# Blocks of the feed-forward input turned by transposing DMAs instead of TensorE and ScalarE (hybrid attention layer, 8 cores)

## Chip, cores and metric

One Trainium2 chip (trn2), 8 NeuronCores, one program on all of them. Each core takes half of the 128-token blocks of one of the four sequences; nothing is exchanged between cores. The time of a kernel is the device time of its slowest core, in microseconds.

## What is computed

One layer of a streaming encoder, BATCH 4, SEQ 4096, D_MODEL 2048, float32 in and out. Attention (eight MLA heads and eight FoX heads) comes first; the change lies behind it, in this part of the reference:

```python
def rms_norm(x, g):
    xf = x.astype(jnp.float32)
    y = xf * lax.rsqrt(jnp.mean(xf * xf, axis=-1, keepdims=True) + EPS)
    return y.astype(x.dtype) * g
...
    mixed = jnp.concatenate([rms_norm(o_mla, g_out_mla[l]), rms_norm(o_fox, g_out_fox[l])], axis=-1)
    x = x + mixed @ w_out[l]

    # ---- SwiGLU channel mixer ----
    h2 = rms_norm(x, g_ffn_norm[l])
    x = x + (jax.nn.silu(h2 @ w_gate[l]) * (h2 @ w_up[l])) @ w_down[l]

return rms_norm(x, g_final_norm)
```

`w_out` is 2048 x 2048, `w_gate` and `w_up` 2048 x 5632, `w_down` 5632 x 2048.

## The kernel before

Every engine runs a program of its own, written out by hand from common lists of steps; semaphores stand between them (class `Signal`), and a `Stream` leaves out waits that an earlier wait on the same engine covers. All instructions are issued from the short helper methods of `Stream`, so the profile shows the helper's line: L88 a matmul, L91 a TensorE transpose, L94 an activation, L97 a ScalarE copy, L103 a tensor_tensor, L109 a scalar_tensor_tensor, L121 a DMA, L82 a wait. SBUF is one tensor `arena` and PSUM one tensor `bank` with eight banks of 512 float32 columns.

The stages are the input projections, the attention heads, then the list made by `mixer_schedule` (L516): the output projection, the feed-forward part in two token groups (`tg` 0 and 1), and the final norm. A core has sixteen blocks j of 128 tokens.

*Output projection (step `mix`).* For block j, four column parts `ct` of 512 and two halves of the heads, eight matmuls of 512 columns each: 64 matmuls a block, eight banks. Blocks 0 to 3 come in another order, halves first; from block 4 on all 64 of one block stand together. VectorE adds each bank, scaled, onto the residual `x1[j % 8]` (L1575); the last of the eight is the signal `res`. The operand `OTp`, the attention output of two blocks, has two buffers and is loaded from the scratch tensor `OTS` (the profile's s_ots).

*Normalise (step `hn`).* ScalarE squares the block with a running sum (L1262), then Ln and Exp of the sum; VectorE writes the normalised block in bf16 to `hn2[j % 2]`, 128 x 2048, two buffers (L1582). It first waits until the block before the last in the same buffer has been read.

*Turn (step `tr`).* Gates and ups want the block with its 2048 features on the partitions. TensorE transposes 16 pieces of 128 x 128 into two banks (L1101 to L1109), ScalarE copies each bank into `h2T` (L1267 to L1274). In the list, the turn of block j - 2 stands behind the matmuls of block j and its `hn`; those of blocks 0 and 1 behind block 3; those of 14 and 15 behind the second gate and up pair of the feed-forward part (L570). All steps that need banks take them in turn, one after another (`one`, L521).

*`h2T`* is two halves `tt` of [128, 16, 512], four blocks each. Blocks 0 to 7 fill it first, are stored to the scratch `H2S` (the profile's s_h), and come back for `tg` 1; blocks 8 to 15 take their place and serve `tg` 0. So the first gates and ups, with `tt` = 0, want blocks 8 to 11, and those with `tt` = 1 blocks 12 to 15. With `tg` 0 the first two column groups c are done for `tt` = 0 (four groups of 16 matmuls), then for `tt` = 1.

*SyncE's queue* (L1880 to L1894), one iteration for each block j: wait for `res` of j; store `x1` to `X1S` (the profile's s_x; j < 8); in odd j wait for the matmuls of j and load `OTp` for blocks j + 3 and j + 4, two halves of 512 KB; for j = 1 to 8 wait for the store of block j - 1 and for its `hn`, then load the input of block j + 7 into the same buffer (`x_load`, 1 MB); at j = 6 and 10 wait for the copies of block j - 3 and store a half of `h2T`, 2 MB. GpSimd's queue loads the weights: gate and up of c = 1 early, of c = 0 behind block 13, and the next behind block 15.

Of the kernel before, what the change touches and what calls it, by code (L numbers as in the profile page):

```python
# [70 lines left out]
class Stream:  # L71
# [45 lines left out]
    def memset(self, ap, v):  # L117
        return self if self.e is None else self.e.memset(ap, v)

    def dma_start(self, out, in_):  # L120
        return self if self.e is None else self.e.dma_start(out=out, in_=in_)  # L121


def blk_n(m, ty):
# [391 lines left out]
def mixer_schedule():  # L516


    plan, held, number, turn = [], {}, [0], [0]

    def one():  # L521
        b = turn[0] % 8
        turn[0] += 1
        before = held.get(b)
        held[b] = number[0]
        number[0] += 1
        return b, held[b], before

    def put(kind, **kw):
        plan.append(dict(kind=kind, **kw))  # L530

    def mix(j, ct, half, last):
        put("mix", j=j, ct=ct, half=half, first=half == 1, last=last, use=one())

    def transposes(j):
        put("tr", j=j, uses=[one(), one()])

    for j in range(4):
        for ct in range(4):
            mix(j, ct, 1, False)  # L540
            if j == 0 and ct == 3:
                put("last")
    for jj in (0, 2):
        for ct in range(4):
            for j in (jj, jj + 1):
                mix(j, ct, 0, ct == 3)
        if jj == 0:
            put("hn", j=0)
            put("hn", j=1)
    for j in (2, 3):  # L550
        transposes(j - 2)
        put("hn", j=j)
    for j in range(4, 16):
        for ct in range(4):
            for half in (1, 0):
                mix(j, ct, half, half == 0 and ct == 3)
        put("hn", j=j)
        transposes(j - 2)
    for tg in range(2):
        head = 2 if tg == 0 else 4  # L560
        units = [[(c, 0)] for c in range(head)] + [[(c, 1)] for c in range(head)]
        units += [[(c, 0), (c, 1)] for c in range(head, NCH - 2)] + [[(c, tt)] for tt in range(2) for c in (NCH - 2, NCH - 1)]
        n = 0
        for ui, unit in enumerate(units):
            for c, tt in unit:
                put("gate", tg=tg, c=c, tt=tt, n=n, use=one())
                n += 1
            for k, (c, tt) in enumerate(unit):
                put("up", tg=tg, c=c, tt=tt, n=n - len(unit) + k, use=one())
            if tg == 0 and ui == 1:  # L570
                transposes(14)
                transposes(15)
            if tg == 1 and ui == 1:
                put("rs", tg=0)
            if tg == 1 and 2 <= ui < 6:
                put("fin", tg=0, i=2 * ui - 4)
                put("fin", tg=0, i=2 * ui - 3)
        for ct in range(4):
            uses = [one() for i in range(8)]
            if tg == 1 and ct == 3:  # L580
                for i in range(8):
                    put("downi", tg=tg, ct=ct, i=i, uses=uses)
                    put("fin", tg=tg, i=i)
            else:
                for gr in range(11):
                    put("down", tg=tg, ct=ct, gr=gr, uses=uses)
    return plan
# [23 lines left out]
def build_program():  # L611
# [70 lines left out]
    with contextlib.ExitStack() as es:  # L682
# [4 lines left out]
        def bf_bank(i):  # L687
            return banks[i].bitcast(BF16).rearrange("p (a b) -> p a b", a=8)
# [18 lines left out]
        def sigs(name, n):  # L707
            return [sig("%s%d" % (name, i)) for i in range(n)]


        identf, identb = at(0, [128], F32), at(512, [128], BF16)
# [71 lines left out]
        gffn, hn2 = at(72960, [D], F32), (at(44032, [D], BF16), at(81152, [D], BF16))  # L783
        x1 = [at(85248, [D], F32)] + [at(113920 + i * 8192, [D], F32) for i in range(7)]
        h2T = at(171264, [2, 16, 512], BF16)
# [9 lines left out]
        pe_in, pe_at, pe_up, pe_ff = sig("pe_in"), sig("pe_at"), sig("pe_up"), sig("pe_ff")  # L795
        ac_in, ac_at, ac_ff = sig("ac_in"), sig("ac_at"), sig("ac_ff")
        dv_in, dv_at, dv_ff, po_at = sig("dv_in"), sig("dv_at"), sig("dv_ff"), sig("po_at")
# [10 lines left out]
        s_cq = sig("s_cq")  # L808
        l_cq, s_stg, s_vs2, s_OT = sig("l_cq"), sigs("s_stg", 2), sigs("s_vs2", 4), sig("s_OT")
        l_gff, l_gfi, l_x1, l_h2 = sig("l_gff"), sig("l_gfi"), sigs("l_x1_", 8), sigs("l_h2_", 2)  # L810
        s_h2 = sigs("s_h2_", 2)

        l_OTp = [sigs("l_OT%d_" % i, 2) for i in range(2)]
        l_wo = [l_wfk[2 * ct:2 * ct + 2] for ct in range(4)]
# [3 lines left out]
        for d in IN:  # L818
            for i, n in enumerate(d.get("uses", ())):
                both, kind = (ac_in, dv_in), d["kind"]  # L820
# [13 lines left out]
        MIX_READER = {}  # L834
        for d in MIX:
            if d["kind"] in ("mix", "up"):
                MIX_READER[d["use"][1]] = dv_ff
            elif d["kind"] == "gate":
                MIX_READER[d["use"][1]] = ac_ff
            elif d["kind"] in ("tr", "down", "downi"):  # L840
                for use in d["uses"]:
                    MIX_READER[use[1]] = ac_ff if d["kind"] == "tr" else dv_ff
        LAST_LATENT = max(d["use"] for d in ATT if d["kind"] in ("v", "kn", "qn", "qp"))
        LAST_QUERY = SIDE_OF["fq", 7, 0]
        LAST_TR = [d for d in ATT if d["kind"] == "tr" and d["u"]["hi"] == 15 and d["u"]["g"] < 2]
# [32 lines left out]
        def pe_program(pe):  # L878
# [197 lines left out]
            def mix_bank(use):  # L1076
                if use[2] is not None:
                    pe.wait_ge(*MIX_READER[use[2]].at(("bank", use[2])))
                return banks[use[0]]

            for d in MIX:
# [4 lines left out]
                elif kind == "mix":  # L1086
# [11 lines left out]
                        m.then_inc(*pe_ff.up(("mix", j, ct, half), ("mixed", j)))  # L1098
                    else:
                        m.then_inc(*pe_ff.up(("mix", j, ct, half)))  # L1100
                elif kind == "tr":  # L1101
                    j = d["j"]
                    pe.wait_ge(*dv_ff.at(("hn", j)))
                    for half in range(2):
                        mix_bank(d["uses"][half])
                        for kq in range(8):
                            k = half * 8 + kq
                            m = pe.transpose(bf_bank(d["uses"][half][0])[:, kq, :], hn2[j % 2][:, k * 128:(k + 1) * 128], identb)
                        m.then_inc(*pe_ff.up(("tr", j, half)))  # L1109
                elif kind in ("gate", "up"):  # L1110
                    tg, c, tt = d["tg"], d["c"], d["tt"]
                    w, landed = (wg, l_wg) if kind == "gate" else (wu, l_wu)
                    s = weight_slot(tg, c)
                    if tg == 0:
                        pe.wait_ge(*ac_ff.at(("h2T", 8 + tt * 4 + 3)))
                    else:
                        pe.wait_ge(*l_h2[tt].at("h2"))
                    b = mix_bank(d["use"])
# [27 lines left out]
        def act_program(ac):  # L1146
# [109 lines left out]
            for d in MIX:  # L1256
                kind, tg = d["kind"], d.get("tg")
                if kind == "hn":
# [5 lines left out]
                    ac.activation(out=lnr2[:, j:j + 1], in_=ss2[:, j:j + 1], func=AF.Ln, bias=epsb, scale=1.0 / D).then_inc(*ac_ff.up(("ln2", j)))  # L1264
                    ac.wait_ge(*ac_ff.at(("ln2", j)))
                    ac.activation(out=rs2[:, j:j + 1], in_=lnr2[:, j:j + 1], func=AF.Exp, scale=-0.5).then_inc(*ac_ff.up(("rs2", j)))
                elif kind == "tr":  # L1267
                    j = d["j"]
                    i = j % 8
                    if j >= 8:  # L1270
                        ac.wait_ge(*s_h2[i // 4].at("h2"))
                    for half in range(2):
                        ac.wait_ge(*pe_ff.at(("tr", j, half)))
                        ac.copy(h2T[:, i // 4, half * 8:(half + 1) * 8, i % 4 * 128:(i % 4 + 1) * 128], bf_bank(d["uses"][half][0])).then_inc(*ac_ff.up(("h2T", j), ("bank", d["uses"][half][1])))  # L1274
                elif kind == "gate":
                    c, tt, n = d["c"], d["tt"], d["n"]
                    if n >= 2:
# [21 lines left out]
        def dve_program(dv):  # L1299
# [262 lines left out]
            for d in MIX:  # L1562
# [13 lines left out]
                elif kind == "hn":  # L1576
# [1 line left out]
                    dv.wait_ge(*ac_ff.at(("rs2", j)))  # L1578
                    dv.wait_ge(*l_gff.at("g"))
                    if j >= 2:  # L1580
                        dv.wait_ge(*pe_ff.at(("tr", j - 2, 1)))
                    dv.scalar_tensor_tensor(hn2[j % 2], x1[j % 8], rs2[:, j:j + 1], gffn, ALU.mult, ALU.mult).then_inc(*dv_ff.up(("hn", j)))  # L1582
                elif kind == "up":
                    c, tt, n = d["c"], d["tt"], d["n"]
# [173 lines left out]
        def sp_program(sp):  # L1758
# [58 lines left out]
            def OT_load(p, half):  # L1817
                sp.dma_start(OTp[p % 2][:, half * 8:(half + 1) * 8], OTS[(p + 4) % 8][:, half * 8:(half + 1) * 8]).then_inc(*l_OTp[p % 2][half].landed(p))
# [6 lines left out]
            def x_load(j):  # L1825
                a = (8 + j) % 16
                sp.dma_start(x1[j % 8], x_own[a * 128:(a + 1) * 128, :]).then_inc(*l_x1[j % 8].landed(("x", j)))
# [49 lines left out]
            x_load(6)  # L1877
            sp.wait_ge(*s_OT.last())
            x_load(7)
            for j in range(16):  # L1880
                sp.wait_ge(*dv_ff.at(("res", j)))
                if j < 8:
                    sp.dma_start(X1S[j], x1[j]).then_inc(*l_x1[j].landed(("x1s", j)))
                if j % 2 == 1 and j < 13:
                    sp.wait_ge(*pe_ff.at(("mixed", j)))
                    OT_load((j + 3) // 2, 1)
                    OT_load((j + 3) // 2, 0)
                if 1 <= j < 9:
                    sp.wait_ge(*l_x1[j - 1].at(("x1s", j - 1)))
                    sp.wait_ge(*dv_ff.at(("hn", j - 1)))  # L1890
                    x_load(j + 7)
                if j in (6, 10):
                    sp.wait_ge(*ac_ff.at(("h2T", j - 3)))
                    sp.dma_start(H2S[j // 8], h2T[:, j // 8]).then_inc(*s_h2[j // 8].landed("h2"))  # L1894
            sp.wait_ge(*pe_ff.at(("group", 0, 3, 1)))
            sp.dma_start(gfin[0], g_fin.partition_broadcast(128)).then_inc(*l_gfi.landed(0))
            for tt in range(2):
# [131 lines left out]
```

## Time and profile before

| | |
|---|---|
| median of 2 runs | 3904.02 us (3899.98 to 3908.06) |
| profiled execution | 3688.19 us |
| its span (slowest core) | 3686.5 us; the eight cores 3681.8 to 3686.5 |
| granted TensorE clock, mean | 0.994 to 0.995 on all cores |
| TensorE busy | 97% of the span |
| output projection | about 1616 to 1850 us of the span |
| first gates | from 1850.5 us |

The profiled execution is the shorter one; rows below are all from it, and times in rows are microseconds from its span's start unless marked ns.

### The profile page before, as it was taken

The numbers are of one execution on the slowest core, as the hardware profiler recorded it, in microseconds if no ns is written. First come the engines' busy times: TensorE is split into PE (matmuls) and PEld (weight loads), VectorE is DVE, ScalarE is ACT, GpSimd is POOL, SyncE is SP. The second block draws the span as 40 slices with busy tenths as digits, with TensorE's granted clock in tenths as the row PEclk, the third lists the DMA queues.
The fourth block names the chain that finished last, engine by engine and source line by source line (L and its number), as shares of the span: only waits on it lengthen the run. The fifth ranks groups of instructions, "written<-read, shape, count | busy, mean of one in ns | idle before, by whom it ended". The sixth has DMA issues, their size and how long they took to land.

```text
span 3686.5 us, 55209 instructions; the slowest of 8 cores (3681.8 to 3686.5 us)
## 1 busy us (share of the span) xinstructions
PE 3586.3 (97%) x21221; PEld 1849.1 (50%) x21221; DVE 1055.3 (29%) x2455; ACT 1035.2 (28%) x1633; POOL 188.3 (5%) x343
## 2 busy tenths in 40 slices
PE   6999999999989999999999999999999999999999
PEld 2555555565655666654444444444444444444444
DVE  3333323566755444435510100100003100100003
ACT  2222221578776665633210000000001000000001
POOL 0000001000010000000000000010010000001000
PEclk9999999999999999999999999999999999999999
DMA  8534335244261511267144444455287544446542
GB/s 200 130 96 116 100 90 116 77 106 101 69 148 50 104 42 48 41 174 250 61 73 76 75 79 75 75 93 90 35 151 229 101 79 75 76 73 110 87 79 103
DMA packets 181902, 364.35 MB, mean 99 GB/s; under 512 B 72112, under 2 KB 110000, under 8 KB 171728
## 3 DMA queue, kind: packets, MB, share of 16 engines
q0 software_dynamic: 46560, 177.66, 28.2%
q1 hardware_dynamic: 125872, 149.62, 13.4%
q10 hardware_dynamic: 9216, 33.56, 3.1%
q8 instruction: 176, 2.88, 0.3%
q14 instruction: 78, 0.64, 0.1%
HBM read 455.90 MB, written 73.47 MB: 144 GB/s over the span
## 4 chain that ended last, share of the span: by engine, by line
PE 94%; DMA 2%; DVE 2%; issue 1%; ACT 1%; DVEq 0%; SPq 0%; ACTq 0%; POOLq 0%
PE bank L88 93%; DVE arena L109 1%; PE bank L91 1%; DMA arena<-xT 1%; ACT arena L94 0%; DVE arena L100 0%; DMA arena<-s_ots 0%; DVE arena L103 0%; DVE bank L103 0%; DMA arena<-x_own 0%; DMA arena<-w_fk 0%; DMA s_ktf<-arena 0%; DMA s_ots<-arena 0%; ACT arena L97 0%; DVEq L82 0%
## 5 line engine op out<-in xcount | busy, mean ns | idle before, releaser
L88 PE MATMUL bank<-arena 128*128 128x512 bf16 (+4 forms) x20708 | 3566.9, 334 | 85.4 <-ACT arena L94 18.4
L88 PEld LDWEIGHTS bank<-arena 128*128 128x128 bf16 x20708 | 1820.9, 98 | 1813.5 <-issue 140.7
L94 ACT ACTIVATE arena<-bank 128x1024 bf16<-128x1024 f32 (+1 forms) x496 | 391.5, 790 | 1259.1 <-PE bank L88 1257.7
L94 ACT ACTIVATE arena<-arena 128x512 bf16<-128x512 f32 (+6 forms) x266 | 196.7, 742 | 1049.0 <-DVE arena L103 622.5
L94 ACT ACTIVATE arena<-bank,arena 128x512 bf16<-128x512 f32 (+4 forms) x712 | 384.1, 634 | 291.5 <-PE bank L88 256.9
L103 DVE TENSOR_TENSOR arena<-arena,bank 128x512 bf16<-128x512 f32 x176 | 121.1, 688 | 1076.3 <-PE bank L88 1076.3
L103 DVE TENSOR_TENSOR arena<-bank,arena 128x258 f32<-128x258 f32 (+3 forms) x252 | 143.3, 587 | 690.3 <-PE bank L88 648.4
L109 DVE SCALAR_TENSOR_TENSOR arena<-arena 128x128 bf16<-128x128 f32 (+5 forms) x583 | 248.9, 484 | 63.0 <-ACT arena L94 53.5
L109 DVE SCALAR_TENSOR_TENSOR arena<-bank,arena 128x512 f32<-128x512 f32 (+1 forms) x192 | 137.6, 729 | 139.1 <-PE bank L88 119.6
L100 DVE COPY arena<-bank 128x258 f32<-128x258 f32 (+4 forms) x187 | 81.1, 455 | 204.9 <-PE bank L88 153.9
L103 DVE TENSOR_TENSOR bank<-bank,arena 128x512 f32<-128x512 f32 (+3 forms) x256 | 115.6, 493 | 58.3 <-PE bank L88 57.0
L121 POOL DMA_DIRECT2D arena<-w_gate x88 | 46.5, 529 | 897.3 <-PE bank L88 653.1
L106 DVE TENSOR_SCALAR arena<-bank,arena 128x344 bf16<-128x344 f32 x64 | 25.7, 401 | 183.7 <-PE bank L88 172.2
L100 DVE CAST arena<-bank 128x512 bf16<-128x512 f32 x88 | 59.7, 688 | 63.2 <-PE bank L88 63.1
L106 DVE TENSOR_SCALAR arena<-arena 128x512 bf16<-128x512 f32 (+1 forms) x135 | 60.4, 489 | 43.3 <-DMA arena<-xT 42.6
L121 POOL DMA_DIRECT2D arena<-w_up x88 | 46.6, 530 | 489.3 <-PE bank L88 489.3
L121 POOL DMA_DIRECT2D arena<-w_down x88 | 46.6, 540 | 468.8 <-PE bank L88 452.6
L103 DVE TENSOR_TENSOR arena<-arena 128x4 f32<-128x4 f32 (+9 forms) x151 | 56.9, 382 | 35.2 <-ACT arena L94 21.4
L91 PE MATMUL bank<-arena 128*128 128x128 bf16 (+1 forms) x513 | 41.4, 219 | 6.8 <-DVE arena L109 6.3
L91 PEld LDWEIGHTS bank<-arena 128*128 128x128 bf16 (+1 forms) x513 | 32.6, 98 | 15.4 <-issue 9.3
L106 DVE TENSOR_SCALAR arena<-bank 128x512 bf16<-128x512 f32 x32 | 22.0, 691 | 59.9 <-PE bank L88 59.3
L97 ACT COPY arena<-bank 128x1024 bf16<-128x1024 bf16 x32 | 30.5, 1009 | 12.9 <-PE bank L91 12.9
(32 smaller groups left out, 131.7 us busy)
## 6 DMA issues: line engine op xcount, KB each, us to landing
arena<-w_gate POOLq DMA_DIRECT2D x88, 512.0 KB, 5.1
arena<-w_up POOLq DMA_DIRECT2D x88, 512.0 KB, 5.1
arena<-w_down POOLq DMA_DIRECT2D x88, 512.0 KB, 5.3
arena<-xT ACTq DMA_DIRECT2D x64, 512.0 KB, 4.1
arena<-x_own SPq DMA_DIRECT2D x16, 1024.0 KB, 13.2
out<-arena SPq DMA_DIRECT2D x15, 1024.0 KB, 4.0
s_ktf<-arena SPq DMA_DIRECT2D x64, 128.0 KB, 2.0
s_vf<-arena SPq DMA_DIRECT2D x32, 256.0 KB, 2.0
```

Of the source, the lines that this page charges most:

```text
L88: return self if self.e is None else self.e.matmul(out, lhsT=lhsT, rhs=rhs, start=start, stop=stop)
L91: return self if self.e is None else self.e.transpose(out=out, in_=in_, identity=identity)
L94: return self if self.e is None else self.e.activation(**kw)
L97: return self if self.e is None else self.e.copy(out=out, in_=in_)
L100: return self if self.e is None else self.e.tensor_copy(out=out, in_=in_)
L103: return self if self.e is None else self.e.tensor_tensor(out=out, in0=in0, in1=in1, op=op)
L106: return self if self.e is None else self.e.tensor_scalar(out=out, in0=in0, scalar1=scalar1, scalar2=scalar2, op0=op0, **kw)
L109: return self if self.e is None else self.e.scalar_tensor_tensor(out=out, in0=in0, scalar=scalar, in1=in1, op0=op0, op1=op1, **kw)
L121: return self if self.e is None else self.e.dma_start(out=out, in_=in_)
```

## The change

The 16 transposes and two copies of a block, with their two banks, are taken out of the list. SyncE turns the block in one DMA with the transpose flag, from `hn2` in SBUF to `h2T` in SBUF. It issues the turn of block j - 1 in iteration j of its loop, between the OT loads and the load of the next input, after a wait for `hn` of j - 1 (and from block 8 on for the store of that half of `h2T`); block 15's comes behind the loop. VectorE's `hn` of j now waits until the turn of j - 2 has landed, the gates of `tg` 0 until the turns of their half have, and the two stores of `h2T` are issued in iterations 5 and 8, after a wait for the turns of blocks 2 and 3, or 6 and 7.

```diff
-    def dma_start(self, out, in_):
-        return self if self.e is None else self.e.dma_start(out=out, in_=in_)
+    def dma_start(self, out, in_, **kw):
+        return self if self.e is None else self.e.dma_start(out=out, in_=in_, **kw)
...
-    def transposes(j):
-        put("tr", j=j, uses=[one(), one()])
-
...
     for j in (2, 3):
-        transposes(j - 2)
         put("hn", j=j)
...
         put("hn", j=j)
-        transposes(j - 2)
...
-            if tg == 0 and ui == 1:
-                transposes(14)
-                transposes(15)
...
-                elif kind == "tr":
-                    j = d["j"]
-                    pe.wait_ge(*dv_ff.at(("hn", j)))
-                    for half in range(2):
-                        mix_bank(d["uses"][half])
-                        for kq in range(8):
-                            k = half * 8 + kq
-                            m = pe.transpose(bf_bank(d["uses"][half][0])[:, kq, :], hn2[j % 2][:, k * 128:(k + 1) * 128], identb)
-                        m.then_inc(*pe_ff.up(("tr", j, half)))
...
                     if tg == 0:
-                        pe.wait_ge(*ac_ff.at(("h2T", 8 + tt * 4 + 3)))
+                        for j in (8 + tt * 4 + 2, 8 + tt * 4 + 3):
+                            pe.wait_ge(*l_turn[j % 2].at(j))
...
-                elif kind == "tr":
-                    j = d["j"]
-                    i = j % 8
-                    if j >= 8:
-                        ac.wait_ge(*s_h2[i // 4].at("h2"))
-                    for half in range(2):
-                        ac.wait_ge(*pe_ff.at(("tr", j, half)))
-                        ac.copy(h2T[:, i // 4, half * 8:(half + 1) * 8, i % 4 * 128:(i % 4 + 1) * 128], bf_bank(d["uses"][half][0])).then_inc(*ac_ff.up(("h2T", j), ("bank", d["uses"][half][1])))
...
                     if j >= 2:
-                        dv.wait_ge(*pe_ff.at(("tr", j - 2, 1)))
+                        dv.wait_ge(*l_turn[j % 2].at(j - 2))
...
+            def turn(j):
+                i = j % 8
+                sp.wait_ge(*dv_ff.at(("hn", j)))
+                if j >= 8:
+                    sp.wait_ge(*s_h2[i // 4].at("h2"))
+                sp.dma_start(h2T[:, i // 4, :, i % 4 * 128:(i % 4 + 1) * 128], hn2[j % 2].rearrange("t (k d) -> t k d", k=16), transpose=True).then_inc(*l_turn[j % 2].landed(j))
+
             for j in range(16):
...
+                if j >= 1:
+                    turn(j - 1)
                 if 1 <= j < 9:
                     sp.wait_ge(*l_x1[j - 1].at(("x1s", j - 1)))
-                    sp.wait_ge(*dv_ff.at(("hn", j - 1)))
                     x_load(j + 7)
-                if j in (6, 10):
-                    sp.wait_ge(*ac_ff.at(("h2T", j - 3)))
+                if j in (5, 8):
+                    for k in ((2, 3) if j == 5 else (6, 7)):
+                        sp.wait_ge(*l_turn[k % 2].at(k))
                     sp.dma_start(H2S[j // 8], h2T[:, j // 8]).then_inc(*s_h2[j // 8].landed("h2"))
+            turn(15)
```

## Rows read from the trace of the kernel before

**Rows 1.** The page's chain that ended last: shares of the span.

```profile
PE 94%; DMA 2%; DVE 2%; issue 1%; ACT 1%; DVEq 0%; SPq 0%; ACTq 0%; POOLq 0%
```

**Rows 2.** The chain in order of time, 1600 to 1900 us: start, us, what.

```profile
1619.56 13.30 DMA arena<-x_own
...
1657.90 15.84 DMA arena<-s_ots
...
1673.88 13.97 PE bank L88 x64
1687.86 0.89 PE bank L91 x16
...
1849.63 0.89 PE bank L91 x16
1850.52 13.81 PE bank L88 x64
1864.34 1.35 PE bank L91 x24
...
1868.78 31.24 PE bank L88 x144
```

**Rows 3.** Groups by line and form, 1600 to 1900 us (columns as on the page).

```profile
L97 ACT COPY arena<-bank 128x1024 bf16<-128x1024 bf16 x32 | 30.5, 1009 | 12.9 <-PE bank L91 12.9
L91 PE MATMUL bank<-arena 128*128 128x128 bf16 x268 | 17.6, 219 | 0.0
```

**Rows 4.** DMA view, 1346 to 1353 and 1386 to 1398 us: queue packets, MB, share; issues.

```profile
q1 hardware_dynamic: 1040, 0.52, 26.2%
...
s_ots<-arena SPq DMA_DIRECT2D x1, 512.0 KB, 4.2
...
q1 hardware_dynamic: 4160, 1.05, 41.2%
```

**Rows 5.** SyncE's waits, 1650 to 1850 us, and its DMA issues in order of time.

```profile
SPq L82 <- DVE arena L109: 163.1, 15, 14.7
...
1661.47 0.33 SPq L121 DMA_DIRECT2D arena<-x_own  x1
1669.54 0.32 SPq L121 DMA_DIRECT2D s_x<-arena  x1
1669.96 0.64 SPq L121 DMA_DIRECT2D arena<-x_own  x1
...
1671.71 1.85 SPq L121 DMA_DIRECT2D arena<-s_ots  x2
```

**Rows 6.** Stretches: us, busy of each engine, PEclk, DMA share, GB/s.

```profile
1634.00:1648.00 14.00, 14.00 (x58) 6.02 (x58) 8.93 (x14) 0.00 (x0) 0.00 (x0) 0.88 1.02 338
...
1661.00:1690.00 29.00, 27.21 (x163) 13.74 (x161) 18.24 (x19) 9.81 (x14) 0.00 (x0) 1.00 1.01 293
1690.00:1750.00 60.00, 60.00 (x327) 29.12 (x325) 32.71 (x36) 18.55 (x27) 0.00 (x0) 1.00 0.66 231
1750.00:1854.00 104.00, 104.00 (x566) 50.57 (x565) 57.69 (x64) 31.25 (x45) 2.11 (x4) 1.00 0.21 62
```

**Rows 7.** Issues at 1669.54, 1669.96 and 1671.71 us, with us to landing.

```profile
s_x<-arena SPq DMA_DIRECT2D x1, 1024.0 KB, 13.0
...
arena<-x_own SPq DMA_DIRECT2D x1, 1024.0 KB, 15.7
...
arena<-s_ots SPq DMA_DIRECT2D x2, 512.0 KB, 19.0
```

**Rows 8.** VectorE in order of time: start, us, instructions, idle before.

```profile
1680.58 2.35 DVE L109 SCALAR_TENSOR_TENSOR arena<-arena 128x2048 bf16<-128x2048 f32 x1 [2.51 <-ACT arena L94]
1682.85 6.14 DVE L109 SCALAR_TENSOR_TENSOR arena<-bank,arena 128x512 f32<-128x512 f32 x8
```

**Rows 9.** VectorE in order of time at the end of block 15.

```profile
1849.80 0.75 DVE L109 SCALAR_TENSOR_TENSOR arena<-bank,arena 128x512 f32<-128x512 f32 x1 [1.04 <-PE bank L88]
...
1853.56 2.35 DVE L109 SCALAR_TENSOR_TENSOR arena<-arena 128x2048 bf16<-128x2048 f32 x1 [3.00 <-ACT arena L94]
```

More of the change, by code:

```diff
@@ L810, in build_program @@
         l_gff, l_gfi, l_x1, l_h2 = sig("l_gff"), sig("l_gfi"), sigs("l_x1_", 8), sigs("l_h2_", 2)
-        s_h2 = sigs("s_h2_", 2)
+        s_h2, l_turn = sigs("s_h2_", 2), sigs("l_turn", 2)
         l_OTp = [sigs("l_OT%d_" % i, 2) for i in range(2)]
@@ L839, in build_program @@
                 MIX_READER[d["use"][1]] = ac_ff
-            elif d["kind"] in ("tr", "down", "downi"):
+            elif d["kind"] in ("down", "downi"):
                 for use in d["uses"]:
-                    MIX_READER[use[1]] = ac_ff if d["kind"] == "tr" else dv_ff
+                    MIX_READER[use[1]] = dv_ff
         LAST_LATENT = max(d["use"] for d in ATT if d["kind"] in ("v", "kn", "qn", "qp"))
```

## Prediction

> **What bounds the kernel now.** I read the chain of waits first: it is TensorE for 94% of the span [rows 1]. So an edit pays what it takes off TensorE's own queue, or the waits that end there. Then the chain in the stage that the diff touches, the output projection (sixteen blocks of 128 tokens, j = 0 to 15) and the first gates [rows 2]. From 1673.88 us on it is a strict alternation: 13.81 us of 64 matmuls of one block, then 0.89 us of 16 transposes, and so on up to the transposes at 1849.63; after them 13.81 us of the four first gate and up groups (tt = 0), and only then something else: TensorE turns blocks 14 and 15, ScalarE copies them, and the next gate starts at 1868.78. Ahead of 1673.88 it is different: TensorE waits for the OT load that was issued at 1657.90. The table of instruction groups [rows 3] shows the two forms at stake: 268 transposes and 32 copies of 1.009 us. The copies are no link of the chain except at its end, and the 16 transposes of a block cost 0.89 us in the chain, 56 ns each.
>
> **What the change removes.** Transposes of blocks 2 to 13: twelve pieces of 0.89 us in the chain, 1687.86 to 1849.63, 12 x 0.89 = 10.68 us. Transposes of blocks 14 and 15 with ScalarE's copies behind them: 1868.78 - 1864.34 = 4.44 us. Those of blocks 0 and 1 are worth nothing: they lie in front of block 4, which starts when the OT load lands, and that load is issued ahead of every turn. Sum 15.12 us. More than that can't go: what is left in the stretch is the 13.81 us per 64 matmuls, 216 ns each, and the OT load. ScalarE's 32 x 1.009 = 32.3 us go too, beside TensorE and so for nothing, the last ones excepted, which are in the 4.44.
>
> **What it adds.** Sixteen transfers of 512 KB ("turns") on SyncE's queue. No row of this kernel shows a transposing DMA, so two prices have to be bounded: what a turn takes of the 16 DMA engines (R), and what it takes from issue to landing when the engines are free (T).
>
> Nearest rows by size [rows 4]: a quiet 512 KB store in 512-byte rows has 1040 packets at 26.2% of 16 engines over 7 us, 29.3 engine-us, 28 ns a packet, R = 1.83 us, and landed after 4.2 us, so 2.4 us are fixed. Nearest row by shape, as each source row of a 128 x 128 piece is 256 bytes: four loads in 256-byte rows have 4160 packets at 41.2% over 12 us, 79 engine-us, 19 ns a packet. A turn has 128 x 16 = 2048 such rows: 2048 x 19 / 16 = 2.4 us = R, and T = 2.4 + 2.4 = 4.8 us. I take these, the row of the same piece size. Low end: the 512-byte row, R 1.8, T 4.2. High end: a turn also writes columns, and if the writes go in pieces of 32 bytes (16 tokens of 2 bytes) there are 512 KB / 32 = 16384 of them; at the flat 19 ns R = 19.5 us, on the line through the two rows (28 ns at 512 bytes, 19 at 256, so about 11 at 32) R = 11.2 us.
>
> The row for TensorE is 56 ns a transpose in a stream [rows 2]. The Trainium skill (VectorE: DVE Perf Modes, The three transpose paths) puts a 128 x 128 bf16 transpose at 390 ns on TensorE and 1309 ns through the DMA crossbar, and so speaks against this change: sixteen one after another are 20.9 us a block, longer than its 13.81 us of matmuls, and by that estimate the profiled time would be some 217 us longer (reckoned as in rival A). The trace disagrees with the first of its two figures by a factor of seven, 56 ns in a stream and 219 ns for one from start to end [rows 3]; if the second shrinks alike in a stream, it is 3 us a block.
>
> **Where the turns lie.** SyncE runs its loop in order. In iteration j it waits for the finished sum of block j, issues the store of x1, in odd j two OT loads, then turn(j-1), then the load x_load(j+7). It spends 163 us there in 15 waits for VectorE [rows 5], so the issue itself has room. What is queued behind a turn's issue is x_load(j+7), wanted seven blocks later, and the next store. What waits for a landed turn: VectorE's normalise of block j+2 (same hn2 buffer), with the eight additions of the next block queued behind it, and behind these TensorE, whose eight banks take one block; the two H2S stores; and the gates.
>
> *Steady part.* Turn(j-2) is issued at the end of block j-1 and must land by the normalise of j, 3.9 us after the end of block j's matmuls [rows 9]; 0.9 us of its own block's sums lie ahead of the issue: 13.81 + 3.9 - 0.9 = 16.8 us, against T = 4.8 and the transfers ahead of it. From 1690 to 1750 the engines are busy 0.66 of the time, 9.1 us of a 13.81 us block, from 1750 on 0.21 [rows 6]; with R = 2.4 both fit. Cost nothing; the cover is gone where R passes 13.81 - 9.1 = 4.7 us (blocks 5 to 8) and about 11 us (later ones).
>
> *Early part.* From 1661 to 1690 the engines are full, share 1.01 [rows 6], and there a turn queues. Turn(0) goes out ahead of x_load(8), issued at 1661.47; turn(1) goes between the store issued at 1669.54, which landed after 13.0 us (1682.5), and the load issued at 1669.96, which landed after 15.7 us (1685.7) [rows 5, 7]. With its own 2.4 us and turn(0)'s it lands between 1685 and 1690. Block 3's normalise started at 1680.58 and takes 2.35 us, and the eight additions of block 4 were queued behind it [rows 8]. Now it starts at 1685 to 1690 and ends at 1687.4 to 1692.4, the first bank comes free 0.8 us later, 1688.2 to 1693.2; TensorE wants it at 1687.86. New stall: 0.3 to 5.3 us; I take the middle, 2.8. Turn(2) stands behind the OT loads issued at 1671.71, which landed after 19.0 us (1690.7); with three turns ahead of or in it, 1698, and block 4's normalise, itself later now, can't start before 1696 to 1699. So I add nothing for it, nor for these OT loads, wanted at block 6, past 1701.
>
> TensorE's idle time in front of block 4 grows by 1.8 us, as two sets of transposes no longer fill it. Behind the long idle time of the stage, which waits 13.3 us for a load issued at 1619.56 [rows 2], the granted clock was 0.88 over 14 us [rows 6], between its two levels of 1.2 and 2.4 GHz, a loss of 0.12 x 14 = 1.7 us; behind the shorter wait in front of block 4 it was 1.00. I take no loss, and keep 1.7 as the end.
>
> *Last part.* Block 15's last sum starts at 1849.80 and its normalise ends at 1853.56 + 2.35 = 1855.91 [rows 9], 6.28 us after the end of its matmuls at 1849.63. Then turn(15). The four groups with tt = 0 cover 13.81 us. The turn has 13.81 - 6.28 - 0.1 = 7.4 us; it needs 4.8. Cost nothing, and T - 7.4 if T is more. The removed transposes also let the four groups start 0.89 us sooner, which is in the twelve.
>
> **Sum.** -15.12 + 2.8 = -12.3 us. The profiled execution took 3688.19 us (span 3686.5 and 1.7 around it): 3675.9. The median of the runs shown, 3904.02, is 1.0585 times the profiled time, so everything is scaled by that: 3675.9 x 1.0585 = 3891.0 us, 13 us under the median, 0.3%. The likeliest case's own range: full gain to a 7 us smaller one with the stall at its end and the clock's 1.7, and the 0.2% by which the two runs shown differ: 3878 to 3904.
>
> **Rivals.**
> *B, the turns fit but land late.* If R is about 6 us, turns 0 and 1 put 2 x 3.6 = 7.2 us more in front of block 3's normalise (stall 2.8 + 7.2 = 10), blocks 5 to 8 exceed their block by 1.3 us each (4 x 1.3 = 5, part of it slack, I count 3), and T = 2.4 + 6 = 8.4 costs 1.0 at the end: -15.1 + 10 + 3 + 1 = -1, so 3903 us. For: the full engines early on. Against: the row of the same piece size says 2.4.
> *A, the DMA engines become the bound of the stage.* From 1661 the engines have 29 x 1.01 + 60 x 0.66 + 104 x 0.21 = 90.7 us of other work [rows 6], plus 16 R, and all must be over before the gates with tt = 1, at 1868.78 - 15.1 = 1853.7 or 192.7 us later. It decides from 16 R = 192.7 + 15.1 - 90.7, R = 7.3 us: above that the change is a loss; 2% (74 us) is reached at R = 11.9. With 11.2 us the gates start at 1661 + 90.7 + 179 = 1930.9, 62 us later than before: 3750 x 1.0585 = 3970 us. With 19.5 us at 1661 + 90.7 + 312 = 2063.7: +195, 3883 x 1.0585 = 4110 us. For: a turn must write 2-byte elements into 128 partitions, and no row shows small writes into SBUF. Against: nothing in the rows says that the crossing is paid per piece written. The Trainium skill's 1309 ns (VectorE: DVE Perf Modes, The three transpose paths) would be this rival.
> *D, the turn isn't a turn in the DMA but a copy by elements.* 262144 elements x 19 ns / 16 = 311 us each, 16 x 311 = 4980 us of DMA in place of the 193 us that the stretch has: 9000 us and more. The call's transpose flag speaks against it; nothing in the trace does.
>
> **How the numbers follow.** Forecast 0.58, B 0.22, A 0.17 (about two thirds of it past 2%), D 0.03. Predicted 3891.0 us. The range takes in the forecast, B, and A on its line: 3868 (forecast with noise on both medians) to 3970; outside remain A at the flat price and D, some 0.15. About 2% is what a measurement of this kernel can tell from no change: faster by over that 0.01, as only 15 us can be gained; within 0.85; slower 0.14, from A and D.
>
> **What would show it.** Right: the chain holds 64-matmul pieces back to back with no transposes from block 4 on; one short stall of TensorE behind VectorE or a DMA near 1688; the gate with tt = 1 starts with no wait; turns in the quiet part land in about 5 us; engine share between 1690 and 1850 up by 2.4 / 13.8 = 0.17. Wrong: VectorE's normalise waits for DMAs in most blocks, or the share near 1.0 past 1750 (A); the gate with tt = 1 waits on a turn (T over 7.4); several stalls in blocks 4 to 8 (B); a clock below 1.00 after one of them.

## The result and the profile after

| | before | changed |
|---|---|---|
| median of all runs | 3743.87 us (22 runs, 3686.72 to 4394.89) | 3678.81 us (23 runs, 3673.56 to 4376.32) |
| profiled execution | 3688.19 us | 3677.59 us |
| its span | 3686.5 us | 3676.0 us |
| ratio | | 0.9967, 95% interval [0.9959, 0.9976] |

A part of the executions of either kernel is longer because one die runs at a lower granted clock; the ratio leaves these out, and the 3904.02 us from which the prediction was scaled was the median of two such runs. The ratio is a gain of 0.33%, 12 us on 3689. It lies within the 2%, and its interval tells it from none.

The chain of the changed kernel's page, as in [rows 1]:

```profile
PE 93%; DVE 2%; DMA 2%; ACT 1%; issue 1%; SPq 0%; DVEq 0%; ACTq 0%
```

Its chain in order of time around the change, on the slowest core, against [rows 2]:

```profile
1658.81 13.07 SPq L121
...
1673.20 12.10 DMA arena<-arena
...
1687.65 0.75 DVE arena L109
1688.41 0.14 issue
1688.54 152.12 PE bank L88 x704
...
1844.58 2.36 DVE arena L109
...
1847.00 9.40 DMA arena<-arena
1856.41 0.24 issue
1856.65 43.50 PE bank L88 x193
```

The alternation of 13.81 and 0.89 us is gone: 704 matmuls follow one another, eleven times 64. In its place the chain goes through two turns, `arena<-arena`: turn(1), 12.10 us from issue to landing, and turn(15), 9.40 us; ahead of turn(1) it also goes through the 13.07 us that SyncE spends in the issue of turn(0). What the two turns cost stands in TensorE's own order of time (start, us, idle before it and its cause):

```profile
1671.03 13.97 PE L88 MATMUL bank<-arena 128*128 128x512 bf16 x64 [2.98 <-DMA arena<-s_ots]
1688.54 165.92 PE L88 MATMUL bank<-arena 128*128 128x512 bf16 x768 [3.54 <-DVE arena L109]
1856.65 43.72 PE L88 MATMUL bank<-arena 128*128 128x512 bf16 x194 [2.19 <-DMA arena<-arena]
```

An early stall of 3.54 us and one of 2.19 us ahead of the gate with tt = 1. From the start of block 4 to that gate it is 1856.65 - 1671.03 = 185.62 us, against 1868.78 - 1673.88 = 194.90 before: -9.28, and -15.12 + 3.54 + 2.19 = -9.39. By core the early stalls are 0 to 5.0 us in all and the last one 0.28 to 2.24.

The first stall is the predicted one. VectorE in order of time, against [rows 8]:

```profile
1685.38 2.35 DVE L109 SCALAR_TENSOR_TENSOR arena<-arena 128x2048 bf16<-128x2048 f32 x1 [7.58 <-DMA arena<-arena]
1687.65 6.13 DVE L109 SCALAR_TENSOR_TENSOR arena<-bank,arena 128x512 f32<-128x512 f32 x8
```

Block 3's normalise waits 7.58 us for turn(1), and the eight additions of block 4 stand behind it. The DMA view of a quiet stretch, 1800 to 1814 us, gives the price of a turn, against [rows 4]:

```profile
q1 hardware_dynamic: 2080, 0.52, 19.7%
...
arena<-arena SPq DMA_TRANSPOSE x1, 4.4
```

2080 packets, 0.197 x 14 = 2.76 us of the 16 engines, landed after 4.4 us. Another turn, alone in the view from 1828 to 1841 us, took 0.320 x 13 = 4.2 us of them and landed after 4.9. The same view of the issues from 1841 to 1846.9 us, and of the one at 1847:

```profile
q0 software_dynamic: 97, 0.40, 41.7%
arena<-w_gate POOLq DMA_DIRECT2D x1, 512.0 KB, 7.1
arena<-w_up POOLq DMA_DIRECT2D x1, 512.0 KB, 9.7
arena<-arena SPq DMA_TRANSPOSE x1, 12.9
...
arena<-arena SPq DMA_TRANSPOSE x1, 9.4
```

Turn(14) takes 12.9 us and turn(15) 9.4, beside 1 MB of weights. The first of these views, up to 1846.9 us, lists packets of GpSimd's queue (q0) alone: turn(14), issued at 1841.65, had not moved one by then. The quiet turn, issued at 1800.21, moved its first packets 1.1 us later, and here the 16 engines moved nothing at all until 1844.1. So full engines are not all of its lateness; why it started so late is not shown. The stretches, against [rows 6] (last three numbers: clock, DMA share, GB/s):

```profile
1661.00:1690.00 29.00, 22.48 (x104) 9.92 (x103) 12.75 (x14) 5.00 (x8) 0.00 (x0) 1.00 0.96 243
1690.00:1750.00 60.00, 60.00 (x279) 27.20 (x278) 35.92 (x42) 12.50 (x20) 0.00 (x0) 1.00 1.09 286
1750.00:1842.00 92.00, 92.00 (x428) 41.67 (x427) 56.19 (x63) 15.28 (x25) 1.86 (x4) 1.00 0.52 117
...
1856.70:1870.50 13.80, 13.80 (x57) 5.93 (x58) 0.69 (x1) 1.19 (x2) 1.58 (x3) 0.88 0.44 76
```

The engines are full to 1750 now, not to 1690. And behind the 2.19 us idle the granted clock is 0.88 for 13.8 us, which is 1.7 us more. SyncE's issues in order of time:

```profile
1658.81 13.07 SPq L121 DMA_TRANSPOSE arena<-arena  x1
1672.31 0.36 SPq L121 DMA_DIRECT2D arena<-x_own  x1
1672.79 0.35 SPq L121 DMA_DIRECT2D s_x<-arena  x1
1673.20 10.02 SPq L121 DMA_TRANSPOSE arena<-arena  x1
```

SyncE is held in the issue of a turn for 13.07 and 10.02 us. Whether that comes from the transposing is the first question.

### The profile page after: what moved, and what is told of

The parts are those of the page before. It is cut to its first block, busy times and chain, and to the rows that moved or that the text cites. A ratio compares the mean times of both kernels' runs of the same rounds, so it can differ in the third digit from the quotient of the medians.

```text
span 3676.0 us, 54626 instructions; the slowest of 8 cores (3666.6 to 3676.0 us)
## 1 busy us (share of the span) xinstructions
PE 3575.2 (97%) x20965; PEld 1835.3 (50%) x20965; DVE 1053.3 (29%) x2455; ACT 1005.6 (27%) x1601; POOL 188.2 (5%) x343
## 3 DMA queue, kind: packets, MB, share of 16 engines
q8 instruction: 174, 2.85, 0.3%
## 4 chain that ended last, share of the span: by engine, by line
PE 93%; DVE 2%; DMA 2%; ACT 1%; issue 1%; SPq 0%; DVEq 0%; ACTq 0%
PE bank L88 92%; DMA arena<-xT 1%; DVE arena L109 1%; ACT arena L94 1%; DMA arena<-arena 1%; DVE arena L103 0%; DVE arena L100 0%; PE bank L91 0%; SPq L121 0%; DMA s_ktf<-arena 0%; DVE bank L103 0%; ACT L94 0%; ACT arena L97 0%; DVEq L82 0%; DVE arena L106 0%
## 5 line engine op out<-in xcount | busy, mean ns | idle before, releaser
L91 PE MATMUL bank<-arena 128*128 128x128 bf16 (+1 forms) x257 | 24.8, 219 | 6.8 <-DVE arena L109 6.3
```

The source lines that it names most:

```text
L91: return self if self.e is None else self.e.transpose(out=out, in_=in_, identity=identity)
```

## Experiments

The theory: TensorE's queue pays 0.89 us a block, and the turns, cheap in themselves, take some of it back where they land late among other DMAs.

### e1: the turns as plain copies

```diff
-hn2[j % 2].rearrange("t (k d) -> t k d", k=16), transpose=True)
+hn2[j % 2].rearrange("t (k d) -> t k d", k=16))
```

> The changed kernel with its sixteen turns as plain DMAs: same bytes, same 256-byte pieces, same place in SyncE's queue, but the blocks are copied and not turned. Theory (a turn costs what any 512 KB in 256-byte pieces costs, and lands late early on and at the end only because the DMA engines are shared): quiet copies land in 4 to 5 us as the turns did (4.4), the stalls of TensorE at block 5 (0 to 3.5 us by core) and in front of the first gate with tt = 1 (0.3 to 2.2 us) stay, ratio to before 0.995 to 0.998 (3674 to 3681 us). Rival (the crossing itself is dear: it holds SyncE's queue for 8.5 us and so makes the turns late): SyncE is held under 1.5 us an issue, landings in the loaded stretch fall under 9 us, both stalls go, ratio 0.9950 to 0.9957.

Measured: 3677.34 us, ratio 0.9970 [0.9957, 0.9982]. Quiet copies land after 4.1 us (turns 4.4), their 16 landings have a median of 11.5 us (turns 11.5), and the stall in front of the tt = 1 gate is 0.36 to 2.06 us by core. The early stall is smaller than with turns: none on five cores, 1.23 to 1.89 us on three. SyncE in order of time:

```profile
1661.57 0.70 SPq L121 DMA_DIRECT2D arena<-arena  x1
1662.66 11.59 SPq L121 DMA_DIRECT2D arena<-x_own  x1
1674.36 0.36 SPq L121 DMA_DIRECT2D s_x<-arena  x1
1674.78 0.63 SPq L121 DMA_DIRECT2D arena<-arena  x1
1675.50 9.39 SPq L121 DMA_DIRECT2D arena<-x_own  x1
```

SyncE is held nearly as long (11.59 and 9.39 us, against 13.07 and 10.02), only one DMA later, in the plain input load behind the copy. So the part of the rival that said that the hold is under 1.5 us for the copies is met, but the hold itself only moved: it does not come from the transposing. That it comes from the small pieces in SyncE's queue is likely and not shown. The landings and the time stay, and the rival falls; why the early stalls are smaller with copies is open.

### e2: TensorE's transposes kept beside the turns

```diff
+                elif kind == "tr":
+                    j = d["j"]
+                    pe.wait_ge(*dv_ff.at(("hn", j)))
+                    for half in range(2):
+                        mix_bank(d["uses"][half])
+                        for kq in range(8):
+                            ...
+                        m.then_inc(*pe_ff.up(("tr", j, half), ("bank", d["uses"][half][1])))
```

The transposes also get back their places in the list and their two banks, and VectorE waits for them again.

> The changed kernel, with TensorE's 16 transposes of a block left in its queue, results unused (no ScalarE copies, the turns by DMA stay). Theory (the gain is the 0.89 us a block of TensorE's queue): 12 x 0.89 = 10.7 us come back, and up to 1.8 for blocks 14 and 15 less what they cover of the stall there: 3686 to 3690 us, ratio to before 0.999 to 1.001. Rival (the gain came from ScalarE's relief): 3676 to 3680 us as in the changed kernel, ratio 0.996 to 0.998.

Measured: 3688.59 us, ratio 0.9999 [0.9989, 1.001]. Its chain, to be read against [rows 2]:

```profile
1852.94 0.89 PE bank L91 x16
1853.83 13.81 PE bank L88 x64
1867.65 1.79 PE bank L91 x32
1869.43 30.65 PE bank L88 x142
```

The alternation is back and so is the whole time, with no copy on ScalarE. At the end the 1.79 us of transposes even cover the wait for turn(15).

### e5: ScalarE's copies kept beside the turns

```diff
+                elif kind == "tr":
+                    ac.wait_ge(*l_gff.at("g"))
+                    for half in range(2):
+                        ac.wait_ge(*ac_ff.now())
+                        ac.copy(sqw[:, half * 1024:(half + 1) * 1024], gffn[:, half * 1024:(half + 1) * 1024]).then_inc(*ac_ff.up())
```

> The changed kernel with two ScalarE copies of 128x1024 a block added back at their old place (26 of them, blocks 0 to 12, from a constant into scratch; no transposes). Theory (ScalarE's copies lie beside TensorE and are worth nothing): as the changed kernel, 3674 to 3681 us, ratio to before 0.995 to 0.998. Rival (ScalarE's relief is part of the gain): 3684 to 3690 us, ratio 0.999 to 1.001.

Measured: 3675.89 us, ratio 0.9968 [0.9956, 0.9979], as the changed kernel. With e2 this settles the source of the gain for the blocks that have their copies here, 0 to 12: TensorE's queue, not ScalarE. The copies of the last blocks, which stand in the chain of [rows 2] up to 1868.78, are not put back by any run.

### e3 and e9: weight loads after the last turn

```diff
             po.wait_ge(*pe_ff.at(("mixed", 15)))
+            po.wait_ge(*l_turn[1].at(15))
             for tg in range(2):
```

> The changed kernel with GpSimd's weight loads for column group 2 and later held back until the turn of block 15 has landed. Theory (turns 14 and 15 are late at the end because 1 MB of weights shares the DMA engines with them: landings of 12.9 and 9.4 us against 4.4 in the quiet): turn 15 lands in 4 to 6 us, the stall in front of the first gate with tt = 1 falls from 2.2 (slowest core) to under 0.3 us, and the time by 1 to 2 us: 3673 to 3678. Rival (the turns are slow there by themselves, one behind the other): turn 15 lands in over 8 us and the stall stays at about 2 us. Second rival (the weights become late instead): TensorE waits for w_gate or w_up at column group 2, time 3 us or more longer.

> The kernel with late weight loads alone once more, since its interval, [0.9957, 1.0008], tells neither theory apart. Theory: 3673 to 3676 us, ratio 0.9957 to 0.9967, one to two us under the changed kernel's 0.9967 to 0.9970. Rival (weights late instead): 3680 us or more, TensorE waiting for w_gate or w_up.

Measured: e3 ratio 0.9983 [0.9957, 1.0008], inconclusive as a time, since the interval holds both theories: of its twelve runs (median 3688.97 us) six lie between 3672.82 and 3677.40, two at 3700.54 and 3701.62, four above. e9, the same kernel, 3677.8 us, 0.9963 [0.9949, 0.9977]. The view of TensorE shows what the times do not resolve: on none of the eight cores, in either run, is there a stall in front of the tt = 1 gate. On e9's slowest core TensorE runs past it from block 6 on:

```profile
1707.12 283.12 PE L88 MATMUL bank<-arena 128*128 128x512 bf16 x1311 [2.02 <-DVE arena L109]
```

The DMA view of that core, 1838 to 1860 us, with both last turns:

```profile
q1 hardware_dynamic: 4160, 1.05, 34.3%
arena<-w_gate POOLq DMA_DIRECT2D x1, 512.0 KB, 5.8
arena<-w_up POOLq DMA_DIRECT2D x1, 512.0 KB, 8.6
arena<-arena SPq DMA_TRANSPOSE x2, 5.0
```

A median of 5.0 us for the two, against 12.9 and 9.4, and the weights come behind them. So the weights in flight made the last turns late, and they don't become late themselves. The early stalls stay here, as the 2.02 us shows. The predicted 1 to 2 us of time are not shown by this run alone: 0.9963 against 0.9967 is within the intervals.

### e4: input loads two iterations later

```diff
-                if 1 <= j < 9:
-                    sp.wait_ge(*l_x1[j - 1].at(("x1s", j - 1)))
-                    x_load(j + 7)
+                if 3 <= j < 11:
+                    sp.wait_ge(*l_x1[j - 3].at(("x1s", j - 3)))
+                    x_load(j + 5)
```

> The changed kernel with SyncE's input loads x_load issued two iterations later each (still five blocks ahead of use). Theory (the early stall at blocks 5 and 6 comes from the DMA engines being full when turns 0 to 2 are in flight): the stall (0 to 5 us by core in the changed kernel) goes to under 0.3 us on all cores, the first turns land in under 12 us, time 1 to 3 us shorter: 3673 to 3677, ratio 0.9955 to 0.9970. Rival (SyncE's own order holds the turns up, whatever the engines carry): stalls of 1 us and more stay on half of the cores, ratio 0.9965 to 0.9975.

Measured: 3678.08 us, ratio 0.9965 [0.9952, 0.9977]. TensorE on core 5:

```profile
1670.10 181.42 PE L88 MATMUL bank<-arena 128*128 128x512 bf16 x832 [2.92 <-DMA arena<-s_ots]
1853.75 136.53 PE L88 MATMUL bank<-arena 128*128 128x512 bf16 x624 [2.24 <-DMA arena<-arena]
```

From block 4 on 832 matmuls without a stall, so on all eight cores; the stall at the end stays, 0.21 to 2.24 us on seven of them. SyncE on the slowest core, 7:

```profile
1661.07 12.97 SPq L121 DMA_TRANSPOSE arena<-arena  x1
1674.48 0.34 SPq L121 DMA_DIRECT2D s_x<-arena  x1
1674.88 5.09 SPq L121 DMA_TRANSPOSE arena<-arena  x1
```

SyncE is still held for 12.97 us in turn(0), and turn(1) goes out 13.8 us behind it, 14.4 in the changed kernel; but turn(1) now lands after 6.8 us and not 12.1. So the early stall is the input load that was in flight with turn(1), and not the hold in turn(0) by itself. Whether that load delays the turn through the engines or by its place ahead in SyncE's queue, the run does not separate. One part of the expectation missed: turn(0) still lands after 13.7 to 17.1 us by core. The time hardly shows the gain, as the slowest cores keep the other stall.

### e7: both

> Both late input loads and late weight loads in the changed kernel. Theory: neither stall is left, so the whole 15.1 us of the sum are gained, 16 at most where block 4 starts sooner: 3672 to 3675 us, ratio 0.9955 to 0.9962. Rival (what is moved out of the way comes back later as a wait for x_own or weights): a stall of TensorE behind one of these loads, 3676 us or more.

Measured: 3673.68 us, ratio 0.9953 [0.9938, 0.9968], 17 us on 3691, a little more than the 15.1 to 16 expected and within the interval. Block 4 to past the tt = 1 gates is one run of matmuls on every core; on core 4, the slowest:

```profile
1676.39 313.98 PE L88 MATMUL bank<-arena 128*128 128x512 bf16 x1412 [3.44 <-DMA arena<-s_ots]
```

### e8: pieces of 32 bytes

```diff
+                for b in range(8):
+                    c = i % 4 * 128 + b * 16
+                    sp.dma_start(h2T[:, i // 4, :, c:c + 16], hn2[j % 2][:, b * 256:(b + 1) * 256].rearrange("t (k e) -> t k e", k=16)).then_inc(*l_turn[j % 2].landed(j))
```

> The changed kernel with each turn as eight plain DMAs that move the block in pieces of 32 bytes, 16384 of them (blocks copied and not turned): the price that the prediction's rival A named. Theory: the engines then bound the stage, start of the tt = 1 gates at 1661 + 90.7 + 16 R: with R = 11.2 us 3750 us, with R = 19.5 us 3883 us, ratio 1.017 to 1.053, and VectorE waits for turns in most blocks. Rival (pieces of 32 bytes cost no more than those of 256): 3674 to 3681 us, ratio 0.995 to 0.998.

Measured: ratio 1.0239 [1.0213, 1.0266], from the two shortest of five runs, 3770.72 and 3787.32 us (the median of all is 3812.66). This is what rival A looks like. On core 1, the slowest of the profiled run, who waited for whom, 1640 to 1960 us (us in total, times, longest):

```profile
DVE arena L109 <- DMA arena<-arena: 144.0, 13, 17.9
...
PE bank L88 <- DVE arena L109: 56.1, 8, 15.9
```

and two stretches, with the granted clock third from the end:

```profile
1690.00:1750.00 60.00, 36.89 (x149) 15.30 (x148) 17.05 (x18) 7.51 (x12) 0.00 (x0) 0.81 0.83 159
1750.00:1850.00 100.00, 77.92 (x321) 33.02 (x320) 39.61 (x46) 12.52 (x20) 0.00 (x0) 0.89 0.82 159
```

On core 4 its tt = 1 gate starts at 1934.76 us, as the formula gives it for R = (1934.8 - 1751.7) / 16 = 11.4 us. But the engines are only 0.8 busy; there, from 1880 to 1934 us, 65857 packets took 0.564 of them, 7.4 ns a packet or 7.6 us a block. So the time came out near the formula's lower case, and the stated reason, engines full, did not. VectorE waits for one block's pieces before the next normalise may start; but SyncE is also held 14.8 to 21.9 us in the eight issues of a block on core 1, longer than the block's 13.81 us of matmuls. Which of the two binds, the issue or the landing, is not separated. A share of the loss is the clock, 0.81 to 0.92 on core 1 and 0.82 to 0.93 on core 4 from 1690 us on, behind stalls of up to 18.3 and 17.1 us.

### e10: the OT load ahead of the stores, on top of e7

```diff
+                if j == 1:
+                    sp.wait_ge(*pe_ff.at(("mixed", j)))
+                    OT_load(2, 1)
+                    OT_load(2, 0)
                 sp.wait_ge(*dv_ff.at(("res", j)))
                 if j < 8:
-                    sp.dma_start(X1S[j], x1[j]).then_inc(*l_x1[j].landed(("x1s", j)))
+                    for k in ((), (0, 1))[j] if j < 2 else (j,):
+                        sp.dma_start(X1S[k], x1[k]).then_inc(*l_x1[k].landed(("x1s", k)))
...
-            po.wait_ge(*pe_ff.at(("mixed", 1)))
+            po.wait_ge(*pe_ff.at(("mixed", 11)))
             gate_load(0, 1)
```

> The kernel with late input and late weight loads, and the OT load for blocks 4 and 5 issued ahead of the stores of x1 of blocks 0 and 1, with the weight load of column group 1 moved from block 1 to block 11. Theory (TensorE's idle time in front of block 4, 2.6 to 5.0 us by core, is the OT load landing late behind 2 MB of stores and 1 MB of weights): that idle time goes under 1 us, no other stall appears, 3669 to 3672 us, ratio 0.9942 to 0.9955. Rival (the load is late for another reason, as the attention output of the last heads): the idle time stays above 2 us, time as with the two late loads alone, ratio 0.9950 to 0.9960.

> The changed kernel itself, beside the one above on the same chip. Both theories: 3675 to 3680 us, ratio 0.9960 to 0.9975; stalls at blocks 5 and 6 of up to 5 us by core and of 0.2 to 2.3 us in front of the first gate with tt = 1.

Measured on one chip: e10 3670.23 us, ratio 0.9943 [0.9922, 0.9964]; the changed kernel 3679.16 us, 0.9962 [0.9946, 0.9978], with stalls of 0.64 to 3.32 us by core at blocks 5 and 6 and of 0 to 2.08 in front of the tt = 1 gate. The chain of e10 from 1650 to 1900 us is one piece:

```profile
1649.88 250.15 PE bank L88 x1159
```

No idle time is left in front of block 4 on any core; which of the two edits did it, the order of the loads or the later weights, is not shown. It is the fastest version tried, 21 us on 3691 by its ratio. Its interval overlaps those of e7 and of the changed kernel. Beside the changed kernel the runs themselves tell more: nine of its twelve took 3667.45 to 3670.49 us, nine of the changed kernel's twelve 3677.19 to 3679.80, and the rest of both over 3690. The place of e7 between them rests on the stalls seen in the traces.

## Why the prediction was right or wrong

**What failed, the time: the scaling.** "The median of the runs shown, 3904.02, is 1.0585 times the profiled time, so everything is scaled by that." With 22 runs, eleven of before lie between 3686.72 and 3693.0, around the profiled 3688.19, and eleven, the two among them, between 3794.75 and 4394.89. The 5.85% was the distance of two long runs from a short one, and no factor to carry over. Unscaled, the sum gives 3675.9 us; the measured median is 3678.81, and the range of 3868 to 3970 misses it. As a ratio the forecast was 0.9967, which was also measured. The sign that should have stopped me stood in the table: TensorE is 97% busy at a granted clock of 0.995, so the profiled execution has no room to be made shorter by profiling, and two runs 5.85% above it need a reason.

**What was removed.** 15.12 us of the chain. The 12 x 0.89 us are TensorE's: e2 brings the time back and e5 does not. Of the last 4.44 us, 1.35 are transposes in the chain of [rows 2], and most of the rest was the wait for ScalarE's last copies; both are gone. Right.

**R and T of a turn.** 2.4 and 4.8 us predicted; 2.76 and 4.4 measured for one quiet turn, 4.2 and 4.9 for another: T was right there, R low, and 256-byte rows were the right neighbours. The Trainium skill's 1309 ns for 128 x 128 through the crossbar (VectorE: DVE Perf Modes, The three transpose paths) stands against 4.4 us for sixteen, 275 ns each: the measurement decides, and in a stream it is not the price. But T holds only with free engines, and I used it where they are not. The sign that the engines' share would rise by 0.17 missed: it went from 0.66 to 1.09 between 1690 and 1750 and from 0.21 to 0.52 behind. A turn of 2.76 us in each 13.81 us block makes 0.20 of that; some of the rest is input that now comes later, the last load at 1753.32, and the remainder is not accounted for. TensorE had no stall there, as predicted.

**Early part.** Predicted: a stall of 0.3 to 5.3 us at block 5 behind block 3's normalise, 2.8 taken. Measured: 3.54 us on the slowest core, 0 to 5.0 in all by core, at blocks 5 and 6. The mechanism was right, and e4 shows the cause. That 3.54 is so near to 2.8 is partly chance: turn(1) landed at 1685.3, the early end of what was said, and TensorE went on at 1688.54, only 0.7 us after the 1687.86 of before; the other 2.85 us of the stall are there because block 4 started sooner. Turn(2), for which nothing was added, cost 1.85 and 1.84 us at block 6 on cores 2 and 6. The hold of SyncE was not foreseen ("the issue itself has room"): the chain passes through 13.07 us of it, behind which turn(1) went out, and what it costs by itself no run shows.

**Last part.** "It needs 4.8. Cost nothing." This step failed. It was sized with the quiet T, while GpSimd's weight loads start 0.5 us after block 15, with turn(14) queued among them: 9.4 us, 2.0 us past the 7.4 that were there, a stall of 2.19 on the slowest core, and 1.7 us of clock behind it, which I had looked for at block 4 only. e9 removes the stall by moving the weights.

**The sum.** On the slowest core -15.12 + 3.54 + 2.19 + 1.7 = -7.7 us; block 4 also starts 2.85 us sooner, as the OT load landed (its start varies from 1667 to 1674 us over the cores of before), which gives -10.5, the difference of the spans. That the forecast -12.3 met the ratio's -12.2 is partly chance: a missed loss at the end, and an earlier start that no step had.

**Rivals.** B's mechanism, late landing, is the part that is real, at a smaller size than the 14 us it assumed. A was not here: e8 shows that it needs pieces of 32 bytes, and then the engines are still not full. D was not here: 2080 packets a turn.

## What to carry to other kernels

Moving work off a bound engine pays what it took there, less the waits of what replaces it, and those are sized with the transfers that are in flight at that very moment, including the ones another queue starts in the same microsecond. A DMA taken in place of engine work wants its neighbours moved out of its way: loads that had whole blocks of time to spare took back up to 7 of 15 us on the slowest core here. And before anything is scaled to a median, the profiled time, its clock and the spread of the runs have to agree.

## What the runs showed of the hardware that I had not expected

- While the engines were full, from 1658 to 1747 us, SyncE was held 8.4 to 14.2 us in the issue of each turn, and in e1 8.6 to 12.6 us in the load behind each plain copy; in the quiet two turns were issued in 1.37 and 2.03 us.
- After short idle times of TensorE the granted clock can fall for most of a block: 0.88 over 13.8 us in front of the tt = 1 gate behind 2.19 us on core 5, and the same behind 2.24 and 2.00 us on cores 1 and 2; behind 1.91 us on core 6, and 0.28 to 0.54 us on the others, it stayed at 1.00. But it also stayed at 1.00 behind the 3.54 us at block 5 on core 5, so the length of the idle time alone does not decide it.
- A piece of 32 bytes cost the DMA engines 7.4 ns in e8; one of 256 bytes 19 ns in [rows 4], and 21 and 32 in the two quiet turns above. The flat price of rival A was far too high, and so was its line, 11 ns.
